# Front stage of a hybrid decoder layer: who evicts the projection, when records are stored, and the order of the loads

**Profile.** How to read it: one execution, slowest core, us unless ns; L and a number is a source line. 1 busy time by engine, 2 the same in 40 slices (tenths; PEclk the granted TensorE clock), 3 DMA queues, 4 the chain that set the end, 5 groups by cost and what they waited for, 6 DMA issues and landing times. The chain is left out here.

```text
span 1586.7 us, 24662 instructions
## 1 busy us (share of the span) xinstructions
PE 1359.6 (86%) x7098; PEld 1028.5 (65%) x7099; DVE 1145.6 (72%) x2130; ACT 724.4 (46%) x1556; POOL 533.0 (34%) x720
## 2 busy tenths in 40 slices
PE   4999988979897899599999996279999999999920
PEld 1578777866575656477777775157777777777710
DVE  3698778746676757546666664778888989988738
ACT  2321112103344648434444442147777777777633
POOL 1006565652223870012121121134444444444300
PEclk9999999988999979799999998589999999999965
DMA  8423434459986652324334433865888888875597
GB/s 315 125 81 118 151 124 164 167 171 369 308 276 184 177 177 78 133 79 147 132 132 172 158 120 109 296 212 107 239 220 239 260 234 234 252 214 117 118 318 292
DMA packets 138559, 298.31 MB, mean 188 GB/s; under 512 B 22229, under 2 KB 79830, under 8 KB 135999
## 3 DMA queue, kind: packets, MB, share of 16 engines
q1 hardware_dynamic: 110950, 219.74, 40.0%
q0 software_dynamic: 20800, 61.13, 16.6%
q10 hardware_dynamic: 6736, 16.55, 2.9%
HBM read 314.69 MB, written 102.25 MB: 263 GB/s over the span
## 5 line engine op out<-in xcount | busy, mean ns | idle before, releaser
L2669 DVE TENSOR_TENSOR ex_w_lo<-ex_wgu,ex_w_hi 128x1024 fp32r<-128x1024 f32 x192 | 226.1, 1220 | 48.2 <-ACT ex_w_hi L2466 47.6
L2466 ACT ACTIVATE ex_w_hi<-ex_wgu 128x1024 fp32r (+1 forms) x192 | 192.4, 1056 | 44.9 <-issue 32.2
L2429 POOL DMA_INDIRECT scratch_acc<-ex_o,ex_to x48 | 96.1, 2001 | 252.2 <-DVE ex_o L2699 179.5
L120 PE MATMUL ex_ps_h<-ex_w_hi,ex_xT 128*128 128x512 f32 x384 | 156.2, 407 | 4.1 <-DVE ex_x_lo L2663 4.1
L120 PE MATMUL fr_ps_m<-fr_whi,fr_hl 128*128 128x512 f32 (+1 forms) x384 | 141.5, 368 | 20.7 <-DVE fr_io L664 17.1
L122 PE MATMUL ex_ps_h<-ex_w_hi,ex_x_lo 128*128 128x512 f32 x384 | 151.7, 395 | 0.0
L121 PE MATMUL ex_ps_h<-ex_w_lo,ex_xT 128*128 128x512 f32 x384 | 151.0, 393 | 0.0
L121 PE MATMUL fr_ps_m<-fr_wlo,fr_hl 128*128 128x512 f32 (+1 forms) x384 | 139.1, 362 | 0.0
L122 PE MATMUL fr_ps_m<-fr_whi,fr_hl 128*128 128x512 f32 (+1 forms) x384 | 138.7, 361 | 0.0
L1927 POOL TENSOR_SCALAR mx_st<-mx_st 128x1 f32<-128x1 f32 x68 | 29.4, 432 | 267.2 <-ACT mx_j L1971 151.4
L120 PE MATMUL mx_ps_m<-mw_hi,mx_hT 128*128 128x512 f32 x272 | 108.0, 397 | 4.1 <-issue 2.1
(11 more groups left out here) (475 smaller groups left out, 3381.7 us busy)
## 6 DMA issues: line engine op xcount, KB each, us to landing
ex_wgu<-in_w_exp_gate_dram SPq DMA_DIRECT2D x51, 1024.0 KB, 14.7
ex_wgu<-in_w_exp_up_dram SPq DMA_DIRECT2D x51, 1024.0 KB, 13.0
ex_wd<-in_w_exp_down_dram SPq DMA_DIRECT2D x51, 1024.0 KB, 14.1
scratch_rec<-fr_w SPq DMA_DIRECT2D x16, 1112.0 KB, 6.2
s_rec<-scratch_rec SPq DMA_DIRECT2D x32, 556.0 KB, 5.8
scratch_proj<-fr_io SPq DMA_DIRECT2D x16, 640.0 KB, 3.3
scratch_acc<-in_zeros_dram SPq DMA_DIRECT2D x18, 512.0 KB
scratch_x<-mx_x SPq DMA_DIRECT2D x17, 512.0 KB, 2.7
```

The lines of the kernel that those rows point to most:

```text
L120: nc.tensor.matmul(out, hi, w_hi, start=first, stop=False)
L2429: pool.indirect_dma_start(T["acc"], bass.IndirectOffsetOnAxis(to[:, t:t + 1], 0), o[:, t % 2, :], None, compute_op=ALU.add).then_inc(sem(" ...
L2466: A(w_hi[:, par, c * PW:(c + 1) * PW], wgu[:, bass.ds(slot * (KD * 2 * DE) + c * PW, PW)], ACT.Copy).then_inc(S["w_rounded"], 1)
L2669: vec.tensor_tensor(w_lo[:, par, c * PW:(c + 1) * PW], wgu[:, bass.ds(slot * (KD * 2 * DE) + c * PW, PW)], w_hi[:, par, c * PW:(c + 1) * P ...
```

**Starting point.**

- median of 3 runs: 1585.9 us (1585.43 to 1588.25)
- profiled execution, its own time: 1588.73 us
- its span: 1586.7 us
- mean granted TensorE clock: 0.926 of full speed
- busy: PE, DVE, ACT, POOL: 86%, 72%, 46%, 34%

**Task.**

```python
def layer(x, c, p, table, kv_cache=None, h0=None):
    mod = (jax.nn.silu(c) @ p['w_ada'] + p['b_ada'])[:, None, :]
    sh1, sc1, gt1, sh2, sc2, gt2 = jnp.split(mod, N_MOD, axis=-1)
    hn = rms_norm(x, p['g_pre_mix']) * (1.0 + sc1) + sh1
    proj = hn @ p['w_in']
    u, q, k, v = jnp.split(proj, [SSM_WIDTH, SSM_WIDTH + ATTN_WIDTH, SSM_WIDTH + ATTN_WIDTH + KV_WIDTH], axis=-1)
...
    attn, k_st, v_st = attn_prompt(q, k, v, p['attn_sinks'], table)
    ssm_y, h_last = s5_scan(u, ...)
    z = jax.nn.gelu(ssm_y)
    ssm_out = z * jax.nn.sigmoid(z @ p['w_glu'] + p['b_glu'])
    mixed = jnp.concatenate([rms_norm(ssm_out, p['g_ssm_out']), rms_norm(attn, p['g_attn_out'])], axis=-1) @ p['w_out']
    x = x + gt1 * rms_norm(mixed, p['g_post_mix'])
    hn2 = rms_norm(x, p['g_pre_ffn']) * (1.0 + sc2) + sh2
    x = x + gt2 * rms_norm(hier_moe(hn2, ...), p['g_post_ffn'])
```

**Change tried.**

- ScalarE evicts tiles 0 to 14, scaled by the inverse root; before, it did so for tile 0 alone. VectorE adds the bias row to tile t in its turn t+1, in place over 1280 columns. Tile 15 is evicted by VectorE as before.
- The record of a chunk is stored by the sync queue in the turn in which it is spread, where it was stored one turn later.
- The copy of the old states into a record (`H0`) goes from VectorE to ScalarE.
- The first two units of `w_ada` are loaded ahead of the small parameters; GpSimd's loads of `ssm_b` wait for the last part of `w_in` instead of for the folded modulation.
- The modulation rows of the samples are picked by one matmul each, where the last rows had one of their own.

```diff
--- before.py
+++ after.py
@@ -180,7 +180,7 @@
         Ea, ES = E[:, 0:2048].rearrange("p (r g m) -> p r g m", r=2, m=16), E[:, 2048:].rearrange("p (r g m) -> p r g m", r=2, m=16)
         modP = s.sb("modP", [P, 2, D])
         flat = modP[:, :, :].rearrange("p a d -> p (a d)")
-        pick = flat[:, 0:4 * NS].rearrange("p (a n) -> p a n", a=4)
+        pick = flat[:, 0:4 * SR].rearrange("p (a n) -> p a n", a=4)
         biasB, sT = flat[:, 0:INW], flat[:, INW:].rearrange("p (k n) -> p k n", k=KD)
         gcol = s.sb("gcol", [P, KD])
         c_in, c_act = x[0:NRW, 0, :], x[0:NRW, 1, :]
@@ -255,7 +255,7 @@
                 sp.dma_start(w_bufs[:, u % 4, :], T["w_ada"][0, u * P:(u + 1) * P, 0:2048]).then_inc(unit_in[u % 4], 16)
 
             def store(t):
-                sp.wait_ge(out_v, t * 3 + 1)
+                sp.wait_ge(out_v, t + 3 if t == NPT - 1 else t + 1)
                 sp.dma_start(pv[:, t, :], proj[:, (t + 1) % 2, :]).then_inc(stored[(t + 1) % 2], 16)
 
             def spread(c):
@@ -269,14 +269,16 @@
             def store_rec(c):
                 sp.wait_ge(kq_moved[c % 2], (c // 2 + 1) * L // 2 * 16)
                 sp.wait_ge(kq_pool[c % 2], (c // 2 + 1) * L // 2 * 16)
-                sp.wait_ge(n_out, c * 2 + 2)
-                sp.wait_ge(tab_v, c * 3 + 3)
+                sp.wait_ge(n_out, c * 3 + 3)
+                sp.wait_ge(tab_v, c * 2 + 2)
                 sp.wait_ge(tab_p, c * 2 + 2)
                 sp.dma_start(T["rec"].rearrange("g q w -> q g w")[:, c * 2:c * 2 + 2, :], rec[:, c % 3]).then_inc(rec_out[c % 3], 16)
 
             sp.dma_start(c_in[0:1, :], T["c_prompt"]).then_inc(c_loaded, 16)
             sp.dma_start(c_in[1:NRW, :], T["c_sample"]).then_inc(c_loaded, 16)
             sp.dma_start(ident[:, :], T["ident"]).then_inc(c_loaded, 16)
+            unit(0)
+            unit(1)
             sp.dma_start(sgn[:, :], T["sgn"]).then_inc(params, 16)
             for h in range(2):
                 sp.dma_start(lam_in[:, 0, h, :], T["ssm_lam_re"][0]).then_inc(params, 16)
@@ -291,7 +293,7 @@
                 hv = T[name].rearrange("a (n b) g p -> (b g) (a n) p", n=2)
                 for n in range(2):
                     sp.dma_start(h_in[:, :, n, r ^ n, :], hv).then_inc(params, 16)
-            for u in range(4):
+            for u in range(2, 4):
                 unit(u)
             sp.wait_ge(cT_done, 1)
             sp.dma_start(x[:, 0, :], xp[:, 0, :]).then_inc(x_in[0], 16)
@@ -312,12 +314,10 @@
                     sp.wait_ge(singles, 1)
                     sp.dma_start(T["r8"], V("rr", 2)[:, 1, :]).then_inc(small_out, 16)
                     sp.dma_start(T["hpre"], hpre.rearrange("q b g -> q (b g)")).then_inc(small_out, 16)
-                for c in chunks_at(t - 2):
-                    store_rec(c)
                 for c in chunks_at(t - 1):
                     spread(c)
-            for c in chunks_at(NPT - 2):
-                store_rec(c)
+                for c in chunks_at(t - 1):
+                    store_rec(c)
             store(NPT - 1)
             sp.wait_ge(stored[0], 8 * 16)
             sp.wait_ge(stored[1], 8 * 16)
@@ -337,7 +337,7 @@
             for h in range(2):
                 at = 64 + 32 * h
                 pool.dma_start(gain[at:at + NRW, :], T["g_pre_mix"][:, h * 512:(h + 1) * 512].partition_broadcast(NRW)).then_inc(consts, 16)
-            pool.wait_ge(folded, 1)
+            pool.wait_ge(w_in[KD - 1], 16)
             for r, name in enumerate(("ssm_b_re", "ssm_b_im")):
                 bv = T[name].rearrange("a g p c -> p (a g) c")
                 for h in range(2):
@@ -415,11 +415,13 @@
                 for h in range(2):
                     A(sT[:, 4 * h:4 * h + 4, :], ps_t[:, h, 0:4 * SR].rearrange("p (k n) -> p k n", k=4), ACT.Copy).then_inc(sT_ready, 1)
 
-            def out_first():
-                act.wait_ge(rstd_ready, 1)
+            def out(t):
+                act.wait_ge(rstd_ready, t + 2 if t else 1)
+                if t:
+                    act.wait_ge(stored[(t + 1) % 2], (t + 1) // 2 * 16)
                 for c, (c0, n) in enumerate(cols):
-                    act.wait_ge(mm_done, c + 1)
-                    A(proj[:, 1, c0:c0 + n], ps_m[:, c, 0:n], ACT.Copy, scale=st[:, 0, 3:4]).then_inc(out_a, 1)
+                    act.wait_ge(mm_done, t * 3 + c + 1)
+                    A(proj[:, (t + 1) % 2, c0:c0 + n], ps_m[:, c, 0:n], ACT.Copy, scale=st[:, (t + 1 if t else 0) % 4, 3:4]).then_inc(out_a, 1)
 
             def out_s():
                 act.wait_ge(s_mm, SAMPLE_MM)
@@ -436,6 +438,7 @@
                 n = R(c % 3, "N")
                 A(n[:, :, 0:P], ps_n[:, c % 2], ACT.Copy).then_inc(n_out, 1)
                 A(n[:, :, P:], ps_n[:, c % 2, :, 0:NST], ACT.Copy).then_inc(n_out, 1)
+                A(R(c % 3, "H0"), h0[:, 0, :, c * 2:c * 2 + 2].rearrange("q b g -> q g b"), ACT.Copy).then_inc(n_out, 1)
                 if c >= 2:
                     act.wait_ge(kq_moved[c % 2], c // 2 * L // 2 * 16)
                     act.wait_ge(kq_pool[c % 2], c // 2 * L // 2 * 16)
@@ -462,7 +465,7 @@
             for k in range(5, KD):
                 split(k)
             square(2)
-            out_first()
+            out(0)
             move(1)
             root(2)
             square(3)
@@ -478,6 +481,8 @@
                     root(t + 3)
                 for c in chunks_at(t - 1):
                     tables(c)
+                if t < NPT - 1:
+                    out(t)
 
         @blk.tensor
         def _(pe):
@@ -511,7 +516,7 @@
                 if c < 2:
                     pe.wait_ge(s_out, BIAS_IN)
                 if c >= 2:
-                    pe.wait_ge(n_out, (c - 1) * 2)
+                    pe.wait_ge(n_out, (c - 1) * 3)
                     pe.wait_ge(kq_a, c - 1)
                 for n in range(2):
                     last = nc.tensor.transpose(ps_n[:, c % 2, n, :], NB[:, c % 2, n, :, :].rearrange("q j c -> q (j c)"), ident[:, :])
@@ -527,7 +532,7 @@
             def product(t):
                 pe.wait_ge(moved_v, t * 2 + 2)
                 for c, (c0, n) in enumerate(cols):
-                    pe.wait_ge(*((out_a, c + 1) if t == 1 else (out_v, (t - 2) * 3 + c + 2)))
+                    pe.wait_ge(out_a, (t - 1) * 3 + c + 1)
                     for k in range(KD):
                         last = three_products(nc, ps_m[:, c, 0:n], hi[:, t % 2, k, :], lo[:, t % 2, k, :], columns(whi[:, k, :], c), columns(wlo[:, k, :], c),
                                               k == 0, k == KD - 1)
@@ -554,12 +559,11 @@
 
             def sample_rows():
                 for h in range(2):
-                    last = nc.tensor.matmul(ps_x[0:NS, 1 + h, :], pick[:, 2 + h, :], modB[:, :], start=True, stop=True)
+                    last = nc.tensor.matmul(ps_x[0:NS, 1 + h, :], pick[:, 2 + h, 0:NS], modB[:, :], start=True, stop=True)
                 last.then_inc(mods_mm, 1)
                 pe.wait_ge(moved_v, 2)
                 for h in range(2):
-                    nc.tensor.matmul(ps_t[0:NS, h, :], pick[:, h, :], modB[:, :], start=True, stop=True)
-                    last = nc.tensor.matmul(ps_t[NS:SR, h, :], ident[:, 32 * h:32 * h + 1].broadcast_to([P, SR - NS]), modB[:, :], start=True, stop=True)
+                    last = nc.tensor.matmul(ps_t[0:SR, h, :], pick[:, h, :], modB[:, :], start=True, stop=True)
                 last.then_inc(mods_mm, 1)
 
             pe.wait_ge(c_ready, 1)
@@ -656,17 +660,19 @@
                     vec.tensor_tensor(lo[:, t % 2, part, :], ps_t[:, h, :].rearrange("p (k n) -> p k n", k=4),
                                       hi[:, t % 2, part, :].bitcast(F32), ALU.subtract).then_inc(moved_v, 1)
 
-            def out(t):
+            def out_last(t):
                 dve.wait_ge(rstd_ready, t + 2)
                 dve.wait_ge(stored[(t + 1) % 2], (t + 1) // 2 * 16)
                 for c, (c0, n) in enumerate(cols):
                     dve.wait_ge(mm_done, t * 3 + 1 + c)
                     vec.scalar_tensor_tensor(proj[:, (t + 1) % 2, c0:c0 + n], ps_m[:, c, 0:n], st[:, (t + 1) % 4, 3:4], biasB[:, c0:c0 + n], ALU.mult, ALU.add).then_inc(out_v, 1)
 
-            def add_first():
-                dve.wait_ge(out_a, 3)
-                dve.wait_ge(s_out, BIAS_IN)
-                vec.tensor_tensor(proj[:, 1, :], proj[:, 1, :], biasB, ALU.add).then_inc(out_v, 1)
+            def add_bias(t):
+                dve.wait_ge(out_a, t * 3 + 3)
+                if t == 0:
+                    dve.wait_ge(s_out, BIAS_IN)
+                b = (t + 1) % 2
+                vec.tensor_tensor(proj[:, b, :], proj[:, b, :], biasB, ALU.add).then_inc(out_v, 1)
 
             def fold():
 
@@ -718,8 +724,9 @@
                 for k in range(2):
                     for n in range(2):
                         then(vec.tensor_copy(h0[:, k, 4 * n:4 * n + 4, :].rearrange("q b g -> q (b g)"), ps_t[:, 1, (n * 2 + k) * P:(n * 2 + k + 1) * P]))
```

(14 more changed lines are left out.)

**Outcome.** Change in run time: -1.7%.

The changed kernel takes 1558.4 us (median of 4 runs, 1555.0 to 1561.9), the kernel before beside it 1585.7 us: a ratio of 0.9828, 95% interval 0.9801 to 0.9855, some 27 us. The profiled execution has a span of 1560.1 us, 26.6 us less than before.

A forecast was written before the change was run, and what follows sets the result against it. TensorE was taken as nearly the bound in the front stage. Gaps 16 us, clock 7 and start 4, less 2 for new table waits, sum to 25 us, giving 1561 us, range 1550 to 1574.

The forecast's parts named there:

- both causes: Front stage: VectorE evicts last in its turn, and waits 22.3 us for record stores; TensorE waits 17.1 us for banks.
- The trade: VectorE, each front-stage turn: 1.80 us of evictions given up for one addition of 1.49 us.
- The forecast's way to a slower kernel: Front stage: addition before tables and sync queue's waits make TensorE wait for tables, clock falls stay; 1590 us, slower 0.04.
- 16 us of gaps: Front stage: TensorE's gaps counted as gone, 16 us.
- 7 us of clock: Front stage: 7 us gained from the granted clock, which fell to 0.50 after TensorE's longest gaps.
- 2 us given back for new waits on tables: Front stage: 2 us lost again to new waits on the tables.
- Another count in the forecast: Front-stage turns: about 88 matmuls at 100 per 17 us is 15 us a turn; 14 turns 210 us, not 238.
- the sum: Whole front: gaps, clock and start, less the new table waits, give 25 us, all on the path.
- The start: Start of the front: 4 us gained by two ada units ahead of small loads and B loads behind w_in.
- Later stages: Behind the front: these stages keep their length.

**Why the time came out as forecast, and which step was wrong.**

**The main cause.** The kernel became some 27 us faster (1585.7 to 1558.4 us) mainly because a record is now stored in the turn in which it is completed. Before, VectorE waited 22.3 us in six places for one of three record buffers, its evictions came late, and TensorE stood still. With that one part alone put into the kernel before, it took 1572.4 us beside 1587.3, a ratio of 0.9900 (0.9873 to 0.9927), and the front stage was 18.8 us shorter, where the whole change made it 31.0 us shorter. With that part alone taken out of the changed kernel, it took 1583.8 us, and the front was 24.8 us longer. The other parts are smaller: with the evictions given back to VectorE the front was 4.6 us longer, with both load parts undone 8.0 us. Added to the 18.8 us, that makes 31.4 us, near the 31.0.

**The step that was wrong: who gives the gain.** The forecast named both causes, VectorE evicting last in its turn and its waits for the record stores, and did not divide the gain between them. It put ScalarE's evictions first, since a bank then comes free at once. With the evictions given back to VectorE in the changed kernel, the time was 1559.4 us, and the front 4.6 us longer; TensorE's waits for banks were 7.6 us, not 17.1. With ScalarE evicting but the stores late, TensorE's waits only changed their name: 18.4 us for tables instead of 17.1 for banks. The row "PE waits for DVE's eviction" was right about the last thing that TensorE waited for; what made VectorE late was mostly in VectorE's own row, the wait for the store. The trade made VectorE hardly lighter: the addition was taken as 1.49 us against 1.80 us of evictions, and it took 1.65 us on average. The forecast's way to a slower kernel was that TensorE waits for tables instead and takes 1590 us; that is nearly what the run with the late stores shows, 1583.8 us. In the changed kernel those waits are 2.3 us.

**The size of the turns and the tail was right.** Turns are the stretch from the transposition of prompt tile 1 to that of tile 15, the tail is from there to S5. Forecast were 16 us of gaps and 7 us of clock gone, and 2 us given back for new waits on tables, 21 us net. Measured were 22.2 us (17.9 and 4.3): with as many matmuls as before, TensorE's idle time fell by 15.7 us and its busy time by 6.5 us, which I put down to the clock, as it was 0.50 for some microseconds behind three of the longest gaps and is 1.00 all through the turns now. The waits for tables are 2.3 us, where they were 1.9. The Trainium skill says in "TensorE: Matmul & The Clock Gate", Part 1, that the clock is gated by how busy the engine has been, with 1.2 and 2.4 GHz as its two levels; the trace agrees, with matmuls of 0.63 us in the slow stretch at 222 us before, and of 0.39 us after it.

Another count in the forecast was near by luck. It takes 88 matmuls a turn at the 100 per 17 us of one window without gaps, 210 us for 14 turns instead of 238. The trace has 82 a turn, and the changed kernel does 91 per 17 us; the two errors cancel, and the 14 turns took 215.1 us instead of 233.0. By that count the gain would be 28 us, and not the 21 us that went into the sum.

**The start was sized at half.** Forecast were 4 us, from two units of `w_ada` ahead of the small loads and the `ssm_b` loads behind `w_in`. Measured were 8.8 us to the transposition of tile 1. With the loads of `ssm_b` alone back in the middle of the `w_in` stream, 7.7 us of that were lost; with those loads early, the two early units gave 0.3 us (75.27 against 74.98 us at tile 1), no more than chance, and with them late 3.4 us. While the `ssm_b` loads ran in the middle of `w_in`, the DMA engines were fully busy and moved 198 GB/s, after 412 GB/s just before. What the sum had no term for is the clock here: with the `ssm_b` loads early it was 0.54 from 50 to 60 us, and 4.5 of the 7.7 us are longer busy time for the same 217 matmuls. The `ssm_b` loads fetch 16 floats, 64 B, at a time. The Trainium skill, "DMA: Bandwidth & Descriptors", section "Why small descriptors are slow (HBM only)", says that each packet and each descriptor of a transfer from HBM has a fixed cost beside its bytes; the trace agrees in kind, with 0.46 MB of these loads taking 85.4% of the engines' time in a stretch in which 0.36 MB of another load took 19.0%.

**Later stages.** They were to keep their length, and in the two traces they are 4.4 us longer. Over eight kernels with the same code there, that part of the span went from 1233.7 to 1243.5 us, so the 4.4 us are not shown to be an effect of the change. They are also why the span fell by 26.6 us and the front by 31.0. The time came nearer to the forecast than its parts did, which is in part luck: the front gave 31.0 us in the trace where the sum had 25, and the medians differ by 27.3.

**What stays open.** The evictions are worth 4.6 us in the front of the trace with the stores in their turn; with the stores late the turns are 1.4 us shorter and the tail 4.1 us longer than in the kernel before. The times settle neither. That the record store comes later behind the late bias addition was read from the code and from one row, and not tried. The small runs of the `ssm_b` loads were not changed by themselves. The `H0` copy and the picked sample rows were not tried by themselves.

**What to carry to other kernels.**

When an engine waits for another's last operation, ask first what that other engine waited for earlier in its turn: 22.3 us of waits for a buffer's store on VectorE were behind more than half of 17.1 us of waits on TensorE, which were 7.8 us with the stores alone changed, and moving the last operation elsewhere while the stores stayed late only turned them into waits for an earlier operation. Store a buffer as soon as it is complete when it is one of few that go round. And keep loads of many short runs out of a stream that the critical path waits for: count what the stream loses, not the bytes that they bring.

**What the runs showed of the hardware that was not expected.**

- With half a megabyte in runs of 64 B under way beside the `w_in` stream, the DMA engines moved 198 GB/s at a busy share of 1.07, after 412 GB/s, and the start took 7.7 us longer, 4.5 us of it at the lower clock.
- On one queue, 512 KB in runs of 4 KB landed in 3.6 us, and 128 KB in runs of 64 B in 6.3 us.
- In the two kernels whose stores were early and whose VectorE evicted, TensorE had six gaps of at most 1.6 and 1.7 us, and the clock was 1.00 over the window of the turns; in the kernel before a gap of 2.2 us stood ahead of a stretch at 0.50. Not every such gap did: of the four gaps of 2.1 and 2.2 us there, three were followed by one, and the gap at 200 us was not.
- The part of the kernel behind the front, the same code in all eight, took between 1233.7 and 1243.5 us.
